# Reordering ScalarE and VectorE in an output projection, and DMA issue at the start of a mixer stage

## What was changed

In the output projection, ScalarE's `x_high_and_square` in round n takes the element that VectorE added in the round before, and VectorE does a round's `x_element` ahead of its weight split in all rounds but the first of a chunk; inside `x_element` the order is low part, sum, scale. In the mixer stage, the store of the first group's strict matrices is issued ahead of most loads and the load of its blocks right after the keys'; the second group's store and load come ahead of the first group's inverses, for which the block buffer is doubled; the loads of the next pair's operands, queries and gate are issued after the second group's inverses; and GpSimd's level masks are made between the two groups. The DMA scratch of the program is set to 8192 bytes.

```diff
@@ -870,14 +870,15 @@
                     split_out(n + 2)
                 else:
                     first_split(n + 2 - UNITS_OUT)
-                if n > KT:
-                    x_high_and_square(n - KT - 1)
+                if n >= KT + 2:
+                    x_high_and_square(n - KT - 2)
                 if n in (KT, 2 * KT):
                     y_root(n // KT - 1)
                 if n == 2 * KT + 3:
                     x_root(0)
                 copy_out(n)
-            x_high_and_square(2 * KT - 1)
+            for e in (2 * KT - 2, 2 * KT - 1):
+                x_high_and_square(e)
             y_root(2)
             for k in range(KT):
                 x_high_and_square(2 * KT + k)
@@ -931,16 +932,14 @@
                                          in1=hi[:, k, chunk(ch)].bitcast(F32), op0=ALU.mult, op1=ALU.subtract
                                          ).then_inc(x_lo, 1)
 
-            def x_element(e):
-                k = e % KT
+            def x_element(e, since):
+                if e >= since + 3:
+                    x_low(e - 3)
+                if e >= since + 1:
+                    add_y(e - 1)
                 scale_y(e)
-                if k >= 1:
-                    add_y(e - 1)
-                if k >= 3:
-                    x_low(e - 3)
-
-            def x_tail(ch):
-                last = ch * KT + KT - 1
+
+            def x_tail(last):
                 add_y(last)
                 for e in (last - 2, last - 1, last):
                     x_low(e)
@@ -1031,20 +1030,20 @@
                 if n < KT:
                     for e in (KT + 2 * n, KT + 2 * n + 1):
                         heads_low(e)
+                if n >= KT and n % KT:
+                    x_element(n - KT, 0)
                 if n + 2 < UNITS_OUT:
                     split_out(n + 2)
                 else:
                     split(0, n + 2 - UNITS_OUT)
-                if n == 2 * KT:
-                    x_tail(0)
-                if n >= KT:
-                    x_element(n - KT)
-            x_tail(1)
+                if n in (KT, 2 * KT):
+                    x_element(n - KT, 0)
+            x_tail(2 * KT - 1)
             for k in range(KT):
-                x_element(2 * KT + k)
+                x_element(2 * KT + k, 2 * KT)
                 if k == 5:
                     split(0, 2)
-            x_tail(2)
+            x_tail(3 * KT - 1)
 
             one(0, True, False)
             with dve.Fori(1, F_PARTS - 1) as i:
@@ -2107,7 +2106,7 @@
 
     last_part = len(BLOCK_PARTS) - 1
     blocks_of = [[("block", g, part) for part in range(last_part + 1)] for g in range(len(groups))]
-    r_steps = [("strict", 0), ("gather", 0), ("tokens", 0)] + blocks_of[0] + [("strict", 1)]
+    r_steps = [("strict", 0), ("gather", 0), ("tokens", 0), ("strict", 1)] + blocks_of[0]
     r_steps += blocks_of[1][0:1] + [("gather", 1), ("tokens", 1)] + blocks_of[1][1:]
     for g in range(1, len(groups) + 1):
         inverse, blocks = [], []
@@ -2254,7 +2253,7 @@
         BE_RO, KA_AL, KA_RO = 0, 1, 2
         tu = s.sb("tu", [P, 2, 4, 2, P])
         nn, p1 = s.sb("nn", [P, 2, 4, P]), s.sb("p1", [P, 4, P])
-        blocks, turned = s.sb("blocks", [BLOCKS, BLOCK * BLOCK]), s.sb("turned", [BLOCKS, BLOCK * BLOCK])
+        blocks, turned = s.sb("blocks", [BLOCKS, 2, BLOCK * BLOCK]), s.sb("turned", [BLOCKS, BLOCK * BLOCK])
         share = s.sb("share", [BLOCKS, BLOCK * BLOCK // 4])
         tok = s.sb("tok", [P, 2, 2, 3, P])
         xs, sas = s.sb("xs", [P, P]), s.sb("sas", [P, P])
@@ -2334,24 +2333,27 @@
                                  a["state_wkv"][0][:, 2 * i + hh:2 * i + hh + 1].rearrange("b o v k -> v (b o) k")
                                  ).then_inc(state_in, 16)
 
-            def strict_blocks(g):
+            def strict_saved(g):
                 if g:
                     sp.wait_ge(blocks_in, 16 * g)
                 sp.wait_ge(dve_done, strict_done(g))
                 part_waits(sp, parted)
                 sp.dma_start(dense(strict_d), nn[:, g % 2, :, :]).then_inc(strict_out, 16)
-                if g:
-                    sp.wait_ge(blocks_out, 32 * g)
+
+            def blocks_loaded(g):
+                if g >= 2:
+                    sp.wait_ge(blocks_out, 32 * (g - 1))
                 sp.wait_ge(strict_out, 16 * (g + 1))
                 part_waits(sp, parted)
-                sp.dma_start(blocks.rearrange("z (i j) -> z i j", j=BLOCK), diagonal(strict_d)).then_inc(blocks_in, 16)
+                sp.dma_start(blocks[:, g % 2, :].rearrange("z (i j) -> z i j", j=BLOCK), diagonal(strict_d)
+                             ).then_inc(blocks_in, 16)
 
             def inverse_blocks(g):
                 if g:
                     sp.wait_ge(tu_in, 32 * g)
                 sp.wait_ge(blocks_done, BLOCK_OPS * (g + 1))
                 part_waits(sp, parted)
-                for dram, of in ((t_d, blocks), (u_d, turned)):
+                for dram, of in ((t_d, blocks[:, g % 2, :]), (u_d, turned)):
                     sp.dma_start(diagonal(dram), of.rearrange("z (i j) -> z i j", j=BLOCK)).then_inc(blocks_out, 16)
                 if g >= 2:
                     sp.wait_ge(pe_done, PE(f"sa{groups[g - 2][-1]}"))
@@ -2362,16 +2364,15 @@
 
             load_q(0)
             sp.dma_start(bias8[:, :], bias[0:1, :].to_broadcast([P, NH])).then_inc(bias_in, 16)
-            load_v(0, 0)
+            strict_saved(0)
             sp.wait_ge(keys_zero, 1)
             load_k(0, 0)
             load_k(0, 1)
+            blocks_loaded(0)
+            load_v(0, 0)
             sp.wait_ge(state_zero, 1)
             load_states(0)
             load_v(0, 1)
-            early.load(sp, 1)
-            load_q(1)
-            load_gate(0)
             with nc.allow_non_contiguous_dma("a column of gains"):
                 sp.dma_start(ln_w[:, :], a["rwkv_ln_w"][0].rearrange("(k p) -> p k", p=P)).then_inc(once_in, 16)
 
@@ -2379,9 +2380,15 @@
                 for item in r_steps:
                     kind = item[0]
                     if kind == "strict":
-                        strict_blocks(item[1])
+                        if item[1]:
+                            strict_saved(item[1])
+                            blocks_loaded(item[1])
                     elif kind == "block" and item[2] == last_part:
                         inverse_blocks(item[1])
+                        if item[1] == 1:
+                            early.load(sp, 1)
+                            load_q(1)
+                            load_gate(0)
                     elif kind == "st_in" and item[2] == 1 and item[1] + 1 < NPAIR:
                         sp.wait_ge(pe_done, PE(f"st_in{item[1]}.1"))
                         part_waits(sp, parted)
@@ -2428,15 +2435,18 @@
             pool.wait_ge(once_zero, 6)
             pool.memset(state_sq[:, :, :], 0.0).then_inc(state_zero, 1)
             pool.memset(al_seq_all[:, :], 0.0).then_inc(state_zero, 1)
-            level_masks(pool, levels, levels_made)
 
             def rwkv_steps():
                 for item in r_steps:
+                    if item == ("block", 1, 0):
+                        level_masks(pool, levels, levels_made)
                     if item[0] == "block":
                         if item[2] == 0:
                             pool.wait_ge(blocks_in, 16 * (item[1] + 1))
                             part_waits(pool, parted)
-                        invert_blocks(pool, blocks, turned, share, blocks_done, item[1], item[2])
+                        if item[1] and item[2] == last_part:
+                            pool.wait_ge(blocks_out, 32 * item[1])
+                        invert_blocks(pool, blocks[:, item[1] % 2, :], turned, share, blocks_done, item[1], item[2])
                     elif item[0] == "state_out":
                         i = item[1]
                         pool.wait_ge(act_done, ACTS(f"state_out{i}.1"))
@@ -4036,7 +4046,7 @@
     import concourse.bacc as bacc
     from concourse.bass_utils import run_bass_kernel_spmd
 
-    nc = bacc.Bacc("TRN2", target_bir_lowering=False, num_devices=1)
+    nc = bacc.Bacc("TRN2", target_bir_lowering=False, num_devices=1, dynamic_dma_scratch_size=8192)
     arrays, a, o = {}, {}, {}
     for name, value in inputs.items():
         value = np.ascontiguousarray(value)
```

## The program it belongs to

```
x  = x + rms_norm(mix @ w_out) * g_post            # "y" in the kernel: output projection
h  = rms_norm(x) * g_pre
x  = x + rms_norm((silu(h @ w_gate) * (h @ w_up)) @ w_down) * g_ffn_post
# RWKV-7 per head and token:
sa    = state @ kk
state = state * w - outer(sa, kk * a) + outer(v, k)
y     = state @ r
```

## Baseline

| what | us |
|---|---|
| profiled execution, its own time / span of the trace | 3741.6 / 3739.6 |
| PE busy, DVE busy, ACT busy, POOL busy | 3448.5, 1811.5, 1217.0, 406.0 |
| output projection of layer 0 / of layer 1 begins (first split of the heads) | 1288.5 / about 2770 |
| PE waits at L1080 (`sum_y`) in 1290 to 1440 / in 2765 to 2920 | 15.9 / 15.9, two waits each |
| PE in 1340 to 1360, in 1360 to 1380, in 1380 to 1400 | busy 20.00, 10.95, 19.07; granted clock 1.00, 0.74, 1.00 |
| PE in 1400 to 1420, in 1420 to 1440 | busy 11.02, 20.00; granted clock 0.87, 0.87 |
| matmuls on PE in the same five stretches | 121, 50, 113, 61, 104 |
| mixer stage: first matmul, last bulk of the stage | 530.03, about 1280 |
| first strict matrices: store issued, blocks' load issued, GpSimd begins | 543.01, 553.41, 555.39 |
| bulk loads issued ahead of that store | 536.56 to 542.45 |
| second strict matrices: store issued, blocks' load issued, GpSimd works | 572.64, 576.10, 578.17 to 588.2 |
| second inverses: store issued, TensorE goes on | 588.27, 594.41 |

### Its profile

How to read it: one execution, slowest core, us unless ns; L and a number is a source line. 1 busy time by engine, 2 the same in 40 slices (tenths; PEclk the granted TensorE clock), 3 DMA queues, 4 the chain that set the end, 5 groups by cost and what they waited for, 6 DMA issues and landing times. The chain is left out here.

```text
span 3739.6 us, 53150 instructions
## 1 busy us (share of the span) xinstructions
PE 3448.5 (92%) x19948; PEld 3112.4 (83%) x19948; DVE 1811.5 (48%) x3368; ACT 1217.0 (33%) x2254; POOL 406.0 (11%) x876
## 2 busy tenths in 40 slices
PE   7999787999999889999999989988877999999997
PEld 7999674656565588999999988987667999999997
DVE  6444324566666555334433456324665534433436
ACT  5433232545454553111111134112455311111113
POOL 0000113222233032000000000000203100000000
PEclk8999887989999899999999999998989999999998
DMA  4323551122111141111111111223533111111111
GB/s 139 102 96 112 162 178 40 42 67 74 38 41 29 53 144 46 51 45 39 45 45 39 39 35 59 88 72 132 171 95 99 46 40 45 45 44 40 39 51 48
DMA packets 346747, 263.17 MB, mean 70 GB/s; under 512 B 79046, under 2 KB 309770, under 8 KB 346597
## 3 DMA queue, kind: packets, MB, share of 16 engines
q1 hardware_dynamic: 334776, 218.34, 20.0%
q0 software_dynamic: 11824, 42.93, 3.2%
HBM read 202.60 MB, written 58.62 MB: 70 GB/s over the span
## 5 line engine op out<-in xcount | busy, mean ns | idle before, releaser
L449 PE MATMUL ffn_ps<-heads_hi,ffn_w_hi 128*128 128x368 f32 x2496 | 832.6, 334 | 26.3 <-DVE ffn_w_lo L907 24.2
L450 PE MATMUL ffn_ps<-heads_lo,ffn_w_hi 128*128 128x368 f32 x2496 | 829.0, 332 | 0.0
L451 PE MATMUL ffn_ps<-heads_hi,ffn_w_lo 128*128 128x368 f32 x2496 | 826.7, 331 | 0.0
L449 PEld LDWEIGHTS ffn_ps<-heads_hi,ffn_w_hi 128*128 128x128 f32 x2496 | 473.2, 190 | 30.4 <-DVE ffn_w_lo L907 25.7
L450 PEld LDWEIGHTS ffn_ps<-heads_lo,ffn_w_hi 128*128 128x128 f32 x2496 | 472.3, 189 | 2.1 <-issue 1.1
L451 PEld LDWEIGHTS ffn_ps<-heads_hi,ffn_w_lo 128*128 128x128 f32 x2496 | 472.5, 189 | 0.0
L449 PE MATMUL ffn_ps<-ffn_h_hi,ffn_w_hi 128*128 128x368 f32 x1056 | 349.8, 331 | 0.0
L451 PE MATMUL ffn_ps<-ffn_h_hi,ffn_w_lo 128*128 128x368 f32 x1056 | 349.0, 330 | 0.0
L450 PE MATMUL ffn_ps<-ffn_h_lo,ffn_w_hi 128*128 128x368 f32 x1056 | 348.1, 330 | 0.0
L1016 DVE TENSOR_TENSOR mix<-ffn_ps,mix 128x368 f32<-128x368 f32 x480 | 255.2, 541 | 170.8 <-PE ffn_ps L451 170.1
L817 ACT ACTIVATE ffn_w_hi<-ffn_w_raw 128x1024 fp32r<-128x1024 f32 x132 | 136.3, 1047 | 442.3 <-PE ffn_ps L451 442.3
(11 more groups left out here) (494 smaller groups left out, 6162.3 us busy)
## 6 DMA issues: line engine op xcount, KB each, us to landing
ffn_w_raw<-in_w_ffn_gate_dram SPq DMA_DIRECT2D x44, 512.0 KB, 3.8
ffn_w_raw<-in_w_ffn_up_dram SPq DMA_DIRECT2D x44, 512.0 KB, 3.9
ffn_w_raw<-in_w_ffn_down_dram SPq DMA_DIRECT2D x44, 512.0 KB, 3.7
first_w_raw<-in_w_in_ab_dram SPq DMA_DIRECT2D x27, 512.0 KB, 4.0
ffn_w_raw<-in_w_out_ab_dram SPq DMA_DIRECT2D x24, 512.0 KB, 4.1
ffn_w_raw<-in_w_out_c_dram SPq DMA_DIRECT2D x24, 512.0 KB, 4.2
rwkv_prep<-xT POOLq DMA_DIRECT2D x4, 2208.0 KB, 7.4
qkv_proj<-qk_out_sb POOLq DMA_DIRECT2D x16, 552.0 KB, 3.0
```

Of the source, the lines that this page charges most:

```text
L449: pe.matmul(out, w_hi, x_hi, start=first, stop=False)
L450: pe.matmul(out, w_hi, x_lo, start=False, stop=False)
L451: return pe.matmul(out, w_lo, x_hi, start=False, stop=last)
```

## A guess before measuring

TensorE was taken as the bound in both places, its standstills being what counts; 28 (sums) + 8 (clock) + 20 (mixers) + 2 (mixers' clock) = 58 us less, so 3681 us, range 3668 to 3706.

## Measured

Run time went down by 1.7%.

The changed kernel takes 3677.61 us (median of four runs) against 3738.59 us before (median of four); the ratio is 0.9828 with a 95% interval of 0.9802 to 0.9854. One of the four runs took 8224.27 us and is left out of the ratio; nothing in this study explains it. The profiled execution took 3674.35 us, its trace spans 3672.5 us.

What follows compares the result with a forecast made beforehand.

Steps and rivals of the forecast that it cites:

- The ring: Output projection: ScalarE's round of 4.94 us waits 2.26 us for VectorE's sum; eight rounds fall behind by about 7 us.
- The sums: TensorE's stops at the projections' sums of squares: 7 of 7.9 us gone at each of four, 28 us.
- The clock: Projections: the clock is lower after TensorE's stops at the sums; about 2 us more gained at each, 8 us.
- The mixers: Mixer stage: first blocks start about 15 us earlier, shortening TensorE's 23.8 us stop; 20 us, plus 2 for the clock.
- The way to be slower: Postponed loads stop TensorE 30 us or more; GpSimd's slowed sums keep the stops; about 3755 us; slower: 0.03.

Runs made afterwards that it cites:

- The mixers' part alone: The changed kernel with the output projection put back as before; mixer stage, level masks and DMA scratch as changed: 3709.28 us, 0.9929 of the kernel before.

## Looking back

### Why the prediction was right

**The outcome.** 3681 us were forecast, 58 less than before, and 3677.61 measured, 61 less. The main cause is the projection: before, a round of ScalarE and VectorE took 4.9 to 5.7 us where TensorE's unit takes 4.03, and after eight such rounds TensorE stood still for about 7.9 us at the next sum of squares, four times in the two layers. With the new order in the projection alone, and all else as before, the kernel took 3695.37 us against 3737.16, 41.8 us less. With the old order put back in the changed kernel it took 3709.28 us, 31.7 more than the 3677.61; there the projections were 39.6 us longer again, but the mixers ran 10.1 us shorter, which is taken up under "What stays open".

**The ring.** The prediction put the 4.94 us down to ScalarE's high part waiting for a sum that VectorE makes only after the weight split of the same round, and gave the credit to ScalarE being a round behind. The first half holds: in the trace of the kernel before, each step of a round begins as the one before it ends, ScalarE's weight split (1343.92 to 1344.98), VectorE's weight split, scale and sum, ScalarE's high part (1347.23), square, copy and second square, and then the next weight split (1348.86). The steps between these, and behind them a longer round, from the timeline of all engines:

```profile
1345.01 1.23 DVE L907 TENSOR_TENSOR ffn_w_lo<-ffn_w_raw,ffn_w_hi 128x1024 fp32r<-128x1024 f32 x1 [2.75 <-ACT ffn_w_hi L774]
1346.15 0.60 DVE L916 SCALAR_TENSOR_TENSOR mix<-mix,gains,rstd 128x368 f32<-128x368 f32 x1
1346.66 0.54 DVE L925 TENSOR_TENSOR xT<-xT,mix 128x368 f32<-128x368 f32 x1
...
1347.74 0.49 ACT L811 ACTIVATE mix<-xT 128x368 f32<-128x368 f32 x1
1348.14 0.46 ACT L781 ACTIVATE mix<-ffn_ps 128x368 f32<-128x368 f32 x1
1348.50 0.47 ACT L790 ACTIVATE ffn_h<-ffn_ps 128x368 f32<-128x368 f32 x1
...
1350.00 2.02 POOL L752 TENSOR_TENSOR mix<-mix 128x368 f32<-128x368 f32 x1
...
1351.09 1.32 DVE L916 SCALAR_TENSOR_TENSOR mix<-mix,gains,rstd 128x368 f32<-128x368 f32 x1
...
1354.53 1.06 ACT L774 ACTIVATE ffn_w_hi<-ffn_w_raw 128x1024 fp32r<-128x1024 f32 x1
```

The 4.94 us are not the whole of it, which the prediction overlooked. The next round lasts 1354.53 - 1348.86 = 5.67 us, because VectorE's scale takes 1.32 us in place of 0.60 beside a sum of GpSimd. Four of the eight rounds ahead of the first stop are of this kind, so the eight took 42.3 us (1329.14 to 1371.48); after the change the same eight took 33.1 us (1303.27 to 1336.35). The 9.3 us between them are about what TensorE waited: 7.9 us at the sum and 1.1 us for split weights ahead of it. The prediction's eight times 4.94 gave about 7 us; it did no harm, as the forecast took the 7.9 us from the trace.

The credit was too narrow. With ScalarE's lag alone the kernel took 3676.08 us, with VectorE's new order alone 3672.98, both with rounds of 4.02 to 4.03 us. A ring opens at one cut, and either is one.

**The sums, forecast 28 us.** TensorE's wait at them fell from 15.9 to 2.6 us in each layer, 26.6 us in all. The remaining 2.6 us have other causes. At the end of the projection, in the timelines of ScalarE and of GpSimd:

```profile
1366.85 1.06 ACT L817 ACTIVATE ffn_w_hi<-ffn_w_raw 128x1024 fp32r<-128x1024 f32 x1 [4.37 <-PEq L1137]
...
1372.18 1.93 POOL L744 TENSOR_TENSOR ffn_gate<-ffn_gate,ffn_h 128x368 f32<-128x368 f32 x1
```

ScalarE comes to the split of the first FFN weights and waits 4.37 us for a count that TensorE's queue gives only after its last unit; the copies and squares of the last units stand behind it in ScalarE's order. GpSimd's last addition, for which TensorE waits, then takes 1.93 us beside VectorE, where the same line takes 0.99 us when VectorE rests: 0.9 of the 2.6 us. That the rest comes from ScalarE's wait follows from the order of the code and these rows; it was not tried.

**The clock, forecast 8 us.** The projections became 40.9 us shorter. TensorE's waits in them fell by 16.3 us in each layer (in layer 0 from 15.9 + 13.7 + 1.0 + 0.9 to 12.6 + 2.6), 32.6 us in all, so 8.3 us are left for the faster matmuls: 0.22 us each in the stretch with a stop, at a granted clock of 0.74, and 0.17 at 1.00. TensorE's busy time for the 1480 matmuls of the two projections agrees: 268.6 us before, 260.2 after. The term that was missing is the 6 us of smaller waits, for split weights and for the sums of the next squares, that went with the ring; with them the sum would have been 64. That is closer to the 63.8 us that the two places lost between the profiled executions than to the 61 us between the medians, so the nearness of 58 to 61 is in part luck.

**The mixers, forecast 20 us and 2 for the clock.** TensorE's stop ahead of the second group's products went from 23.81 to 3.75 us, 20.1 less, and the stage became 22.9 us shorter; TensorE's busy time in it fell by 2.4 us for the same 3796 matmuls, the part put down to the clock. The forecast named the early store and the overlap of the two groups' trips together; two runs, one execution each, part them. With the early store but without the overlap the stop was 6.95 us and the stage took 737.0 us; with the overlap but all loads ahead of the store they were 19.45 and 754.4 us, against 23.81 and 758.9 before and 3.75 and 735.9 after. The early store does most: before, it left 13.3 us after the stage's first load and, behind the bulk loads, took 10.4 us until the blocks could be loaded (543.01 to 553.41); after, it left at 2.1 us and took at most 2.5 (529.66 to 532.12). The level masks' new place and the DMA scratch were not tried by themselves in the mixers.

**The way to be slower.** It was that the loads put off would hold up the third group, and that GpSimd's sums, slowed beside VectorE, would keep the stops. The loads do hold it up: the third group's store took 11.8 us until its blocks could be loaded, and GpSimd stood still for 21.26 us. But GpSimd had another stop behind it in its order, until 604.00 us, and TensorE's wait for that group stayed at 0.6 us. This delay was real and free: the third group's inverses were stored 85.0 us after the stage's first load, 107.0 us before the change. Of the stops at the sums, GpSimd's slowed addition kept the 0.9 us named above.

**What stays open.** The mixers' part alone gained 27.9 us and not 23. Its mixer stage, with the same code, ran 10.1 us shorter than in the whole change, at a higher granted clock in the middle of it (0.91 against 0.83 from 900 to 960 us); 8.6 of the 10.1 us are less busy time of TensorE for the same matmuls. In two other kernels with this mixer code, each with one half of the projection's new order, the stage took 736.0 us, as in the whole change. The runs show the clock, not why it differs.

### What to carry to other kernels

When two in-order engines hand pieces to each other, look at the period of their round and not at their busy shares: VectorE and ScalarE held about 3.0 and 3.1 us of work in a round of 4.94 us, and the round was still too long, because it was one chain through both. Move either engine's piece by one place, so that it works on what the other made earlier, and the round falls to the pace of the slowest engine, here to TensorE's unit of 4.03 us. And a small transfer on which a chain of round trips hangs goes ahead of bulk loads in its queue, even if some later small transfer then has to wait, as long as that one has slack.

### What the runs showed of the hardware

VectorE and GpSimd slow each other down here. Two instructions of each, from the timelines of VectorE and GpSimd in the projection after the change:

```profile
1325.37 1.33 DVE L908 TENSOR_TENSOR ffn_w_lo<-ffn_w_raw,ffn_w_hi 128x1024 fp32r<-128x1024 f32 x1 [0.59 <-ACT ffn_w_hi L774]
1326.62 1.32 DVE L931 SCALAR_TENSOR_TENSOR heads_lo<-xT,gains,heads_hi 128x368 fp32r<-128x368 f32 x1
...
1325.58 1.96 POOL L752 TENSOR_TENSOR mix<-mix 128x368 f32<-128x368 f32 x1
...
1363.78 0.98 POOL L752 TENSOR_TENSOR mix<-mix 128x368 f32<-128x368 f32 x1
```

GpSimd's sum (L752) takes 0.98 us when VectorE rests and 1.96 us when it starts inside VectorE's weight split; VectorE's low part (L931), which starts inside GpSimd's sum, takes 1.32 us where it takes 0.59 us at 1341.59, with GpSimd at rest. GpSimd's sum began at 1325.58; if it ran only from the end of the weight split (1326.70), it had 0.84 us until its end at 1327.54, and the low part then had 0.40 us left: nearly one after the other. The Trainium skill, in "SBUF — State Buffer", section "Who interferes with whom", says that a VectorE instruction with two SBUF inputs and a GpSimd instruction that reads SBUF contend, over a shared port pair that it calls an exclusive lock. The trace agrees within about 0.2 us on the instructions shown. After the change the rounds are 4.03 us with and without it; before, where VectorE's scale was a step of the ring, it made rounds of 4.94 us into rounds of 5.67.

The clock comes on top of a stop: in the stretch with a stop of 7.9 us the granted clock was 0.74 and a matmul took 0.22 us in the mean, against 1.00 and 0.17 us without the stop. By the difference worked out above, 8.3 of the 40.9 us won in the projections came from that, without a wait that a list of waits would show.
